# Forty-four of 128 expert row gathers placed beside the up tiles, the sparse block routed third, gates staged in halves

**Profile.** How to read it: one execution, slowest core, us unless ns; L and a number is a source line. 1 busy time by engine, 2 the same in 40 slices (tenths; PEclk the granted TensorE clock), 3 DMA queues, 4 the chain that set the end, 5 groups by cost and what they waited for, 6 DMA issues and landing times. The chain is left out here.

```text
span 3165.0 us, 42967 instructions
## 1 busy us (share of the span) xinstructions
PE 2959.6 (94%) x14433; PEld 2475.7 (78%) x14433; DVE 1899.6 (60%) x3378; ACT 938.6 (30%) x1838; POOL 1812.8 (57%) x1154
## 2 busy tenths in 40 slices
PE   6989999999999788889898999999999998999998
PEld 5767899999998676777777667888867887788886
DVE  7763367937887488888885344332276887522225
ACT  2332211111212244444443433221035553322103
POOL 5425676666665555556553224666746764466674
PEclk9999999999999999999999999999999999999999
DMA  8412354364464999999992112323312111222332
GB/s 307 152 69 85 103 159 142 134 243 139 145 224 136 411 413 407 403 413 409 410 402 88 47 34 80 99 93 100 106 67 80 61 61 46 75 98 98 97 104 73
DMA packets 155465, 539.08 MB, mean 170 GB/s; under 512 B 15584, under 2 KB 48480, under 8 KB 138848
## 3 DMA queue, kind: packets, MB, share of 16 engines
q1 hardware_dynamic: 82544, 301.62, 27.5%
q0 software_dynamic: 18432, 134.23, 10.3%
q10 hardware_dynamic: 54384, 101.99, 8.5%
HBM read 485.35 MB, written 52.43 MB: 170 GB/s over the span
## 5 line engine op out<-in xcount | busy, mean ns | idle before, releaser
L2425 POOL TENSOR_SCALAR whi<-ring 128x1024 fp32r<-128x1024 f32 x384 | 416.3, 1084 | 1043.0 <-issue 488.6
L2427 POOL TENSOR_TENSOR wlo<-ring,whi 128x1024 fp32r<-128x1024 f32 x384 | 962.5, 2506 | 32.1
L478 PE MATMUL ps<-norm_hi,whi 128*128 128x384 f32 (+1 forms) x1288 | 493.3, 383 | 15.2 <-ACT A L1330 11.5
L480 PE MATMUL ps<-norm_hi,wlo 128*128 128x384 f32 (+1 forms) x1288 | 452.9, 352 | 0.0
L479 PE MATMUL ps<-norm_lo,whi 128*128 128x384 f32 (+1 forms) x1288 | 452.2, 351 | 0.0
L478 PE MATMUL ps<-whi,mixed_hi 128*128 128x512 f32 x768 | 312.9, 407 | 72.2 <-DVE wlo L2027 69.3
L2451 POOL TENSOR_TENSOR wlo<-ring,whi 128x512 fp32r<-128x512 f32 x126 | 179.6, 1426 | 242.4 <-ACT whi L1414 242.3
L479 PE MATMUL ps<-wlo,mixed_hi 128*128 128x512 f32 x768 | 308.8, 402 | 0.0
L480 PE MATMUL ps<-whi,mixed_lo 128*128 128x512 f32 x768 | 308.1, 401 | 0.0
L478 PE MATMUL ps<-mix_hi,whi 128*128 128x512 f32 x744 | 290.9, 391 | 0.0
L480 PE MATMUL ps<-mix_hi,wlo 128*128 128x512 f32 x744 | 289.7, 389 | 0.0
(11 more groups left out here) (361 smaller groups left out, 6000.3 us busy)
## 6 DMA issues: line engine op xcount, KB each, us to landing
ring<-stream SPq DMA_DIRECT2D x519, 512.0 KB
gelu_map<-A ACTq DMA_DIRECT2D x128, 192.0 KB, 1.9
gate_map<-A ACTq DMA_DIRECT2D x12, 2048.0 KB, 13.0
A<-gelu_map ACTq DMA_DIRECT2D x128, 192.0 KB
A<-gate_map ACTq DMA_DIRECT2D x32, 768.0 KB, 15.7
A<-ada_w SPq DMA_DIRECT2D x10, 2048.0 KB, 7.8
A<-ada_w SPq DMA_DIRECT2D x4, 1024.0 KB, 22.9
X<-x_in SPq DMA_DIRECT2D x1, 2048.0 KB, 19.2
```

What stands on the lines that cost most here:

```text
L478: first = mm(out_, lh, rh, start=start, stop=False)
L480: return first, mm(out_, ll, rh, start=False, stop=stop)
L2425: g.tensor_scalar(h[:], raw[:], 1.0, 0.0, ALU.mult, ALU.add).then_inc(whi_ready, 1)
L2427: g.tensor_tensor(rest[:], raw[:], h[:].bitcast(F32), ALU.subtract).then_inc(split_ready, 1)
```

**Old kernel.**

| what | value |
|---|---|
| median of 3 runs | 3171.29 us (3170.74 to 3174.05) |
| profiled execution, time | 3166.75 us |
| profiled execution, span | 3165.0 us |
| PE busy in the span | 2959.6 us (94%) |
| VectorE busy | 1899.6 us (60%) |
| ScalarE busy | 938.6 us (30%) |
| GpSimd busy | 1812.8 us (57%) |
| moved by DMA | 539.08 MB, mean 170 GB/s |

**Computes.**

```python
def peer_layer(h, w_query, peer_keys1, peer_keys2, peer_u, peer_v):
    ...
    v1, i1 = lax.top_k(s1, PEER_TOPK)                  # 16 of 128, 8 heads
    v2, i2 = lax.top_k(s2, PEER_TOPK)
    cand = (v1[..., :, None] + v2[..., None, :]).reshape(t, PEER_HEADS, PEER_TOPK * PEER_TOPK)
    sc, ci = lax.top_k(cand, PEER_TOPK)
    e1 = jnp.take_along_axis(i1, ci // PEER_TOPK, axis=-1)
    e2 = jnp.take_along_axis(i2, ci % PEER_TOPK, axis=-1)
    idx = e1 * N_KEYS + e2                             # 128 experts for each token
    gates = jax.nn.softmax(sc, axis=-1).astype(h.dtype)
    ...
        u = peer_u[ix]
        a = jax.nn.gelu(jnp.einsum('td,thkd->thk', hx, u), approximate=False)
        vsel = peer_v[ix]
        return jnp.einsum('thk,thkd->td', gx * a, vsel)
```

**Change tried.** The change places each of the 128 gathers, its dot and its addition in a list worked out ahead of time: 44 of them beside the up tiles, in three row buffers, the other 84 spread over the down tiles. All three one-hot passes take 32 up tiles, four tokens a tile. Routing goes in the order of blocks 1, 2, 0, 3, and its steps are dealt to the slots (up tiles) of the first two passes. Each pass stages its gates in two halves of 64 tokens, each half stored on its own (so a piece in HBM is 64 instead of 128 tokens long for each expert). One of the two one-hot buffers is doubled. The partial sums of the sparse block move to other PSUM banks. The diff, cut:

```diff
-EARLY = (18, 8, 8)
+EARLY = 18
 TURNING = 2
-EXPS = (14, 0, 0)
-AMONG = (32, 32, 16)
+AMONG = 32
+EXP_AT = 14
 DENSE = (1, 2, 3)
-NEXT = (2, 3, 0)
-AHEAD = (0, 0, 90)
+ROUTES = (1, 2, 0, 3)
+ROUTE_STEPS = 143
+ROUTES_BEFORE = (1, 2, 4)
 DN = P * len(DENSE)
-ROWS = 9
+TAIL = NKEY - EARLY - len(DENSE) * (TURNING + AMONG)
+UP_SLOTS = len(DENSE) * AMONG + TAIL
+
+
+def route_cost(i):
+
+    return 0.27 if i <= 80 else (1.0 if i < 89 else 0.42) if i < 129 else 2.45 if 132 <= i < 138 else 0.3
+
+
+def deal_routes():
+
+    dealt = [[] for _ in range(len(DENSE) * AMONG)]
+    slot, spent = 0, 0.0
+    for tb in ROUTES[1:]:
+        for i in range(ROUTE_STEPS):
+            if tb == 0 and i == 132 and slot < AMONG or spent >= (3.4 if slot < AMONG else 2.5):
+                slot, spent = max(slot + 1, AMONG if tb == 0 and i >= 132 else 0), 0.0
+            dealt[slot].append((tb, i))
+            spent += route_cost(i)
+    return dealt
+
+
+ROUTE_AT = deal_routes()
+
+
+def last_slot(tb):
+
+    return max(s for s, steps in enumerate(ROUTE_AT) if (tb, ROUTE_STEPS - 1) in steps)
+
+
+EXP_SLOTS = {tb: min(s for s, steps in enumerate(ROUTE_AT) if (tb, 129) in steps) for tb in ROUTES[1:]}
+ROW_PLANES = (48, 54, 58, 0, 4, 8, 12, 40, 44)
+ROWS = len(ROW_PLANES)
+
+
+def place_rows():
+
+    down = UP_SLOTS
+    free = [last_slot(0) + 3, last_slot(0) + 4, last_slot(3) + 3] + [down + 1] * 6
+    rows, slot = [], free[0]
+    while slot < down - 1:
+        b = min(range(3), key=lambda a: free[a])
+        slot = max(slot, free[b])
+        if slot >= down - 1:
+            break
+        dot = slot + 2
+        if dot >= down - 3:
+            dot = max(down + 1, rows[-1][2] + 1)
+        add = dot + (1 if dot < down else 2)
+        rows.append((slot, b, dot, add))
+        free[b] = add + 1
+        slot += 1
+    left = P - len(rows)
+    order = [3, 4, 5, 6, 7, 8, 0, 1, 2]
+    for k in range(left):
+        dot = max(down + 7 + (NKEY - 10) * k // left, rows[-1][2] + 1)
+        b = order[k % ROWS]
+        slot = max(free[b], dot - 6)
+        rows.append((slot, b, dot, dot + 2))
+        free[b] = dot + 3
+        assert slot + 2 <= dot and dot < down + NKEY
+    return rows
...
+USES = [sum(r[1] == ROWS_AT[n][1] for r in ROWS_AT[:n + 1]) for n in range(P)]
+USED_BY = [max([m + 1 for m in range(n) if ROWS_AT[m][1] == ROWS_AT[n][1]], default=0) for n in range(P)]
+
+
+def rows_at(slot, what):
+
+    return [n for n in range(P) if ROWS_AT[n][what] == slot]
+
+
+GATHER, DOT, ADD = 0, 2, 3
...
+        staging = [A[:, first:first + 16, :].rearrange("p a t -> p (a t)").rearrange("p (i t) -> p i t", i=NKEY)
+                   for first in (STAGE, STAGE + 16)]
         routed = accf[:, 1536:1920].rearrange("p (a t) -> p a t", a=3)
         turned = accf[:, 1920:2304].rearrange("p (a t) -> p a t", a=3)
-        hot2, hot1 = (accf[:, 2304 + a * T:2304 + (a + 1) * T].rearrange("p (s i) -> p s i", s=4) for a in range(2))
+        hot1 = accf[:, 2304:2304 + T].rearrange("p (s i) -> p s i", s=4)
+        hot2 = [at.rearrange("p (s i) -> p s i", s=4) for at in (accf[:, 2304 + T:2304 + 2 * T], plane(53))]
...
             done = 0
-            for tb in range(len(DENSE)):
-                expert_up(done, EARLY[tb])
-                done += EARLY[tb]
-                pe.wait_ge(route_ready, tb + 1)
+            for phase in range(len(DENSE)):
+                if phase == 0:
+                    expert_up(done, EARLY)
+                    done += EARLY
+                pe.wait_ge(route_ready, ROUTES_BEFORE[phase])
                 for a in range(3):
                     last = nc.tensor.transpose(ps[:, 2, a * P:(a + 1) * P], routed[:, a, :], ident[:])
                 last.then_inc(route_turned, 1)
                 expert_up(done, TURNING)
                 done += TURNING
-                toks = P // AMONG[tb]
-                with pe.Fori(0, AMONG[tb] // 2) as i:
+                with pe.Fori(0, AMONG // 2) as i:
                     for s in range(2):
                         for k in range(KC):
                             up_step(done, i, s, k)
-                            for at in range(s * toks + k * toks // KC, s * toks + (k + 1) * toks // KC):
-                                tok = tb * P + at
-                                pe.wait_ge(onehot_ready, i * (2 * toks) + tok + 1)
-                                if at % 4 == 0:
-                                    pe.wait_ge(gate_bank_free, i * (toks // 2) + tok // 4 + 1)
-                                out_ = ps_gates[:, at // 4 % 2, at % 4, :]
-                                mm(out_, hot2[:, at % 4, :], hot1[:, at % 4, :], start=True, stop=True)\
+                            if k % 2:
+                                at = k // 2
+                                if at == 0:
+                                    pe.wait_ge(gate_bank_free, i * 2 + phase * AMONG + s + 1)
+                                pe.wait_ge(onehot_ready, i * 8 + phase * P + s * 4 + at + 1)
+                                mm(ps_gates[:, s, at, :], hot2[s][:, at, :], hot1[:, at, :], start=True, stop=True)\
                                     .then_inc(onehot_free, 1)
-                done += AMONG[tb]
+                done += AMONG
             expert_up(done, NKEY - done)
...
+            def store_gates(phase, half):
+
+                act.wait_ge(gate_bank_free, 2 + phase * AMONG + (half + 1) * AMONG // 2)
+                for q in range(2):
+                    g = slice(q * NKEY // 8, (q + 1) * NKEY // 8)
+                    r = slice(q * NKEY // 2, (q + 1) * NKEY // 2)
+                    act.dma_start(gate_map[g, :, 2 * phase + half, :].rearrange("g j n -> j g n"),
+                                  staging[half][:, r, :].rearrange("p (g i) t -> p g (i t)", i=4)).then_inc(gate_stored[q], 16)
+
+            def exp_gates(i):
+
+                act.wait_ge(gate_in, i + 1)
+                g_ap = gates if ROUTES[i] == 0 else routed[:, 2, :]
+                fn(g_ap, g_ap, ACT.Exp).then_inc(gate_exp, 1)
+
+            def weigh(n):
...
+            for k in range(EARLY):
+                gelu_one(k // 2 * 2, k % 2, waits=k >= 2)
+                if k == EXP_AT:
+                    exp_gates(0)
+            done = EARLY
+            for phase in range(len(DENSE)):
+                act.wait_ge(route_turned, phase + 1)
                 fn(turned, ps[:, 2, 0:3 * P].rearrange("p (a t) -> p a t", a=3), ACT.Copy).then_inc(route_taken, 1)
-                if tb == 0:
+                if phase == 0:
                     act.wait_ge(bank_free, 2 + PROD["keys"] + 16)
-                else:
-                    for q in range(4):
-                        act.wait_ge(gate_stored[q], 16 * tb)
                 gelu_out(done)
                 done += TURNING
-                toks = P // AMONG[tb]
-                with act.Fori(0, AMONG[tb] // 2) as i:
-                    for s in range(2):
-                        for b in range(toks // 4):
-                            at = s * toks + 4 * b
-                            act.wait_ge(onehot_free, i * (2 * toks) + 4 + tb * P + at + 4)
-                            fn(staging[:, :, bass.ds(i * (2 * toks) + at, 4)], ps_gates[:, at // 4 % 2, :, :], ACT.Copy)\
-                                .then_inc(gate_bank_free, 1)
-                        gelu_one(done, s, i)
-                done += AMONG[tb]
-
-            act.wait_ge(onehot_free, 4 + DN)
-            exp_gates(3)
+                for b in range(AMONG):
+                    slot = phase * AMONG + b
+                    half = b // 16
+                    if phase and b % 16 == 0:
+                        for q in range(2):
+                            act.wait_ge(gate_stored[q], 16 * (2 * phase - 1 + half))
+                    act.wait_ge(onehot_free, 4 + phase * P + 4 * b + 4)
+                    fn(staging[half][:, :, b % 16 * 4:b % 16 * 4 + 4], ps_gates[:, b % 2, :, :], ACT.Copy)\
+                        .then_inc(gate_bank_free, 1)
+                    gelu_one(done + b // 2 * 2, b % 2)
+                    for i, tb in enumerate(ROUTES):
+                        if i and EXP_SLOTS[tb] == slot:
+                            exp_gates(i)
+                    for n in rows_at(slot, DOT):
+                        weigh(n)
+                    if b % 16 == 15:
+                        store_gates(phase, half)
+                done += AMONG
...
+            for k in range(TAIL):
+                gelu_one(done + k // 2 * 2, k % 2)
+                for n in rows_at(len(DENSE) * AMONG + k, DOT):
+                    weigh(n)
+                if k == 1 or k == 3:
+                    for q in range(2):
+                        act.wait_ge(gate_stored[q], 16 * 5)
+                    for s in range(4):
+                        load_mixed(2 * (k - 1) + s)
+                if k == 5:
+                    for q in range(2):
+                        act.wait_ge(gate_stored[q], 16 * 6)
+                    for m in (0, 4):
```

(162 more changed lines are left out.)

**Effect.** Faster: a run takes 1.5% less time than it did.

The kernel takes 3126.43 us (median of 4 runs, 3122.0 to 3129.99) against 3172.67 us before on the same chip: ratio 0.9852, 95% interval 0.9832 to 0.9872. The profiled execution has a span of 3120.3 us, against 3165.0 us.

What follows compares the result with a forecast made beforehand. The prediction took DMA to bound the down stage before the change and TensorE after it, with VectorE just fitting in the up stage. It summed 3171 - 82 + 8 = 3097 us, 8 times in 10 between 3064 and 3145 us.

Steps and rivals of the forecast that it cites:

- the main term: Down stage: 44 gathers (46.1 MB) removed, TensorE takes over as the limit, stage at 541 us, 82 us less.
- The second term: Up stage: takes on VectorE's dots and additions for 44 rows, loses the pass with eight one-hots a tile; 8 us more.
- TensorE's own 521 us: Down stage: at 177 matmuls in 40 us, 18 matmuls for each of 128 tiles need 521 us.
- the 20 us for the start: Down stage: some 20 us for the first gates and tiles, on top of TensorE's 521 us.
- the removed bytes (113 us): Down stage: 46.1 MB of gathers removed, 113 us at 408 GB/s, which would leave 510 us of transfers.
- I put the up stage at 8 us more: Up stage: VectorE's added work just fits, waits for turned routes stay, the eight-one-hot pass disappears; net 8 us more.
- the account of the gate stores: Up stage: each of six gate stores, now in 1 KB pieces, can hold the activations up; no size of its own.
- a DMA share of 0.49 in the up stage: Up stage before the change: DMA share 0.49, with TensorE busy for 553 of 580 us.
- VectorE's added work: Up stage: a dot of 1236 ns and an addition of 1284 ns for each of 44 rows, 111 us.
- VectorE just fits, but not evenly: Up stage: VectorE at 526 of 580 us; it becomes the limit in the first two one-hot passes, the third has room.

**Why the prediction was right, and where it was off by 29 us.**

The forecast was 3097 us with a range of 3064 to 3145 us; the kernel took 3126.43 us, 46 us less than before. The direction and the main term held. The second term, the up stage, was 40 us too low; the first and what follows the down tiles came out 5.6 and 5.3 us better than forecast, which leaves 29 us.

- **The main cause: the down stage is no longer held by DMA.** It was forecast to fall by 82 us, from a DMA limit of 623 us (254 MB at 408 GB/s, 46 MB of it moved away) to TensorE's own 521 us and some 20 us for the start. It fell from 622.3 to 534.7 us, by 87.6 us, with TensorE busy for 527 of 535 us; the 20 us for the start were too many, TensorE was idle for 8 us in the whole stage. With 36 of the 44 gathers put back beside the down tiles, and all else of the change kept, the down stage took 606.9 us, at a DMA share of 0.99, and the kernel 3155.26 us. Reading the limit that comes next, and not only the removed bytes (113 us), gave this term its size.
- **The mis-sized term: "I put the up stage at 8 us more".** The down tiles start 48.2 us later. The step that failed was the account of the gate stores: it was named that each of the six stores (ScalarE's stores of half a pass of gates to HBM) can hold the activations up, but it got no price. With gate stores of one sixteenth of their size the down tiles start at 1061.9 us, 7 us later than before the change, and the kernel takes 3080.16 us: 40.9 of the 48.2 us hang on the size of those stores. The smaller stores also take 23.6 MB of traffic away, so how much is the hold of ScalarE and how much the traffic is not told apart by this. The trace before had a first price to read: there, too, activation stores behind gate stores took up to 5.3 us to issue, ScalarE waited 56.8 us for such stores to land, and TensorE waited 11.5 us for the gelu.
- **Gathers beside a store lengthen the hold.** Issuing one gate store holds ScalarE for 2.6 to 2.7 us in the two stores ahead of the first gather, and for 8.0 to 11.5 us in the four beside gathers. With 36 gathers put back beside the down tiles the first five stores take 2.6 to 2.9 us, the sixth, beside the gathers that stayed, 7.3 us, and the down tiles start at 1056.5 us. The activation store issued next is held for 6.0 to 7.3 us there without a gather, and for 5.2 to 5.9 us beside gathers; with the small gate stores it never took over 0.36 us. So from the second store on a hold of 8.7 to 10.0 us comes with the store alone, and with the gathers put back it cost little: behind three of four such holds TensorE had no wait over 1 us, behind the other one of 2.1 us. Beside gathers the holds take 13.9 to 16.6 us, some 24 us more for the four (an estimate from these rows). With the gathers put back the down tiles start 46.3 us earlier, so the longer hold is hardly all of it: the rows' work on VectorE and the waits for a row's weight went with the gathers. The prediction counted bytes, with a DMA share of 0.49 in the up stage as room; over the changed up stage the share is only 0.68, but the stores come in bursts, and for a burst there is no room: in the 20 us behind each of the four stores beside gathers the share was 1.03 to 1.06. That it is the traffic of the gathers that slows the issue, and not VectorE's work on the rows, is shown together with the kernel that kept the gathers and cut that work to 8 columns: its four stores beside gathers still took 7.7 to 12.3 us. What in the queue does it, packets or bytes, is not shown. The Trainium skill, "DMA: Bandwidth & Descriptors", section "Issuing engines are not separate DMA queues", says that DMAs started by ScalarE, SyncE or GpSimd run on the same 16 DMA engines and interleave, and that the time to initiate one is "usually small relative to the DMA itself". The first half agrees with the trace, where the three queues of stores, weights and gathers took 22, 26 and 21% of the same 16 engines' time in the up stage. The second holds here for the median piece, 1.3 us of issue beside 16.6 us to landing, but not for the longest, which took 10.8 us to issue.
- **The burst counts, beside the bytes.** The same bytes issued in 512 KB pieces, one behind each following up tile, gave 3097.77 us and 22.1 us of the up stage back. So 22 of the 48 us hang on issuing the store of a whole half pass at once.
- **The path that I first took from the trace was too narrow.** The longest waits run from the held ScalarE over a row's late weight (the gelu of its dot times its gate, made on ScalarE and awaited by VectorE's addition) and VectorE's one-hots to TensorE (9.1 us). With the addition made independent of the weight, those waits went (the longest left is 3.5 us), but TensorE's waits for the gelu rose from 17.7 to 29.3 us, and only 8.0 us came back by the start of the down tiles, 12.6 us by the medians of the runs.
- **VectorE's added work was priced 20 us low, and does cost.** 44 rows at 1236 and 1284 ns made 111 us; in the up stage 41 rows took 1915 and 1281 ns, 131 us. The dot had to wait where it began during GpSimd's split of a weight tile (the last section has the rows); its price had been read in the down stage, where it took 1236 ns. With 8 columns instead of 1024 for each of these rows 19.3 us came back. "VectorE just fits, but not evenly" was right as far as it goes: it is busy for 79 of 80 us between 480 and 560 us, with TensorE idle for 8 us there.
- **The losses don't add up singly.** Gate stores of a sixteenth give back 40.9 us, gathers put back 46.3 us, row work cut to 8 columns 19.3 us, together far more than 48.2 us. That fits a hold of ScalarE that costs when VectorE has no room to catch up, and that lasts longer when gathers run; the second is shown, the first is argued. Only removals one at a time were run, so the shares of the pairs stay open.
- The 5 us after the last down tile were not forecast. Before, the last dot started at 1674.5 us, 2.4 us ahead of the last down matmul; after, at 1621.4 us, 16.1 us ahead of it. That this ends the additions earlier behind the stage is argued, not run.

**What to carry to other kernels.**

When transfers are moved out of a stage that DMA limits, price the stage by its next limit, and then look in the stage that receives them for bursts, not for the mean DMA share: a large store issued by a working engine can hold that engine for longer once other transfers run beside it. Cut such a store into pieces spread over the work (here 22 of 48 us came back), or, not tried here, issue it from an engine that stands outside the chain that feeds TensorE. Take the price of an instruction from a stretch in which the other engines do what they will do beside it. If one way from a held engine to the bottleneck is seen in the trace, look for the second before counting on what closing the first will give.

**What the runs showed of the hardware that was not expected.**

- The issue of two 2048 KB stores took 2.6 to 2.7 us ahead of the first gather and 8.0 to 11.5 us beside gathers. The 192 KB store next behind five of the six took 5.2 to 6.7 us instead of 0.33 us, with gathers or without (6.7 us without, in this kernel; 6.0 to 7.3 us in the one with gathers put back). In all that time ScalarE does nothing else.
- A dot of the same shape took 1.21 to 1.22 us in every one of 87 cases beside the down tiles, and 1.21 to 3.45 us in 41 cases beside the up tiles. GpSimd and VectorE in the kernel after, at one of the long ones:

```profile
722.50 2.39 POOL L2514 TENSOR_TENSOR wlo<-ring,whi 128x1024 fp32r<-128x1024 f32 x1
```

```profile
722.94 3.03 DVE L2120 SCALAR_TENSOR_TENSOR A<-A 128x1024 f32<-128x1024 f32 x1
```

  The dot starts 0.44 us into GpSimd's subtraction and ends 1.08 us behind the end of it (722.94 + 3.03 against 722.50 + 2.39), as if it had run only from there on. It is so throughout: 32 of the 41 dots beside the up tiles start while an instruction of GpSimd's split runs, and all of them end 1.06 to 1.20 us behind its end; the nine that start while none runs take 1.21 to 1.26 us. The other way round, seven subtractions that begin inside a dot take 3.2 to 3.4 us instead of 2.4. The addition, which takes one of its inputs from PSUM, took 1.27 to 1.29 us in all 40 cases there. The Trainium skill, "SBUF — State Buffer", section "Who interferes with whom", says that a VectorE instruction with two SBUF inputs contends with a GpSimd instruction that reads SBUF, and that the contention is an exclusive lock; these rows agree with it, the later one waiting for the end of the earlier.
- TensorE's clock fell with the holes: between 755 and 800 us of the kernel after, where TensorE was busy for 32.2 us, the granted clock was 0.85, and between 800 and 850 us, where it was busy for 45.8 us, 1.00. Directly behind a hole of 4.3 us that began at 1061.7 us its matmuls of 384 columns took 0.52 us, and 0.33 us some 3 us later, the lower and then the upper of its two levels; the granted clock was 0.50 from 1066.0 to 1068.6 us and 1.00 from 1070 to 1076 us.
